# A streamed decoder layer on eight cores: weight reads cut into 4 KB descriptors

## The chip, the cores and the metric

The kernel runs on the 8 cores of one Trainium2 chip. Each core has its own engines (TensorE for matmuls, VectorE, ScalarE, GpSimd, and SyncE, here SP, which issues transfers) and 16 DMA engines that move data between the memory of the chip and the core's on-chip memory. The metric is device time in microseconds of the slowest core, here the median over several executions of the same program. There is no traffic between cores: each computes 32 of the 256 positions of the sequence and reads all weights for itself.

## The reference

One layer of a decoder with d = 2048, 256 positions, float32. All norms are RMS norms; each sub-layer's output is normed and added to the residual.

```python
h = rmsnorm(x, g[0])
proj = h @ w_in[l]                      # 2048 x 7168
aq, ak, av, fz, iv, qz, gz = jnp.split(proj, split_idx, axis=-1)
attn = dilated_attention(...)           # 8 heads of 128, three dilated causal windows
hg = hgrn2(fz, iv, qz, gz, ...)         # 8 heads, gated linear recurrence
x = x + rmsnorm(jnp.concatenate([attn, hg], -1) @ w_out[l], g[1])
cq = rmsnorm(x, g[2]) @ w_cq[l]         # cross-attention, 4 heads of 512, into 256 memory rows
ck, cv = jnp.split(rmsnorm(mem, g[3]) @ w_ckv[l], 2, axis=-1)
x = x + rmsnorm(softmax(cq ck^T) cv @ w_co[l], g[4])
gate, up = jnp.split(rmsnorm(x, g[5]) @ w_gate_up[l], 2, axis=-1)    # 2048 x 11264
x = x + rmsnorm((silu(gate) * up) @ w_down[l], g[6])                 # 5632 x 2048
```

All weights together are about 280 MB, and each core reads all of them once.

## The kernel before, in words

The host lays the weights out in *granules*: a granule is one contiguous block of 128 rows, a row per partition, of 2048 floats (8 KB) each, 1 MB in all. Only the last third of the gate and up weights (w_gu_last) has narrower granules, with rows of 1536 floats (6 KB), 768 KB. The list `stream` has all granules in the order in which TensorE uses them: w_q, w_gz and w_f head by head, then w_k, w_hv, w_av, w_out, w_cq, w_ck, w_cv, w_co, and for the feed-forward part w_gu, a first part of w_down, w_gu_last, and the rest of w_down.

A ring of 11 buffers (`ring`, 11 x 8 KB in each partition) takes the granules in that order. SP runs one long loop over the stream (L285 to L314). For each granule it waits until TensorE has used what stood in the buffer (`granule_used`, L303), then until the granule that stands `on_the_way(g)` places earlier has landed (L307), and issues the transfer (L309). `on_the_way` is 4 for most, 5 for w_gu_last and the part of w_down behind it up to G_DOWN[1], and 3 for the last ten. So 4 transfers are in the queue at any time, and the wait at L307 is the beat of the kernel. The first 11 granules are issued without a wait. Ahead of them SP loads x (L283, two transfers of 1 MB), and on the way it loads three granules of w_out into a part of another buffer (the spare, L297) and the memory rows (L289). The last granule goes in two parts (L313), with rows cut into four runs of 1536 B or 512 B.

TensorE waits for each granule's semaphore and multiplies it with a small operand; the core's 32 positions are all it has, so a granule is used in 1 to 2 us, while the next one takes longer to arrive. In the last 24 granules three extra matmuls (L664) stand behind each. ScalarE issues its own small loads (constants, gains, bias tables) on a second queue. No scheduler orders anything: the order is that of the code, held by semaphores.

The change touches the five transfer calls in SP's loop, at L283, L289, L297 and L309, and one constant.

Of the kernel before, what the change touches and what calls it, by code (L numbers as in the profile page):

```python
# [56 lines left out]
DMA = 16  # L57
RING = 11
SPARE = 3
GRANULE = D  # L60


Q_BY_HEAD = (2, 3, 3, 3, 3, 2, 0, 0)
# [39 lines left out]
def on_the_way(g):  # L103

    if G_END - g <= 10:
        return 3
    return 5 if G_GU[2] <= g < G_DOWN[1] else 4


def trunk(nc, d, beta_dram, out):  # L110
    ctx = ExitStack()
    with ctx:
        def sb(name, shape, dt=F32):
            return ctx.enter_context(nc.sbuf_tensor(name, shape, dt))

        def sem(name):
            return ctx.enter_context(nc.semaphore(name))


        ring = sb("ring", [P, RING, GRANULE])  # L120
        rows = sb("rows", [P, KT, D])
# [42 lines left out]
        g_row_mem = early[0:1, 0:D]  # L164
        spare = early[:, 2560:2560 + SPARE * GRANULE].rearrange("p (n k) -> p n k", n=SPARE)
        tmp = early[:, 2048:2560]
# [20 lines left out]
        granule_landed = [sem(f"granule_landed{i}") for i in range(RING)]  # L187
        spare_landed = [sem(f"spare_landed{i}") for i in range(SPARE)]
        last_landed = [sem("first_part_landed"), sem("second_part_landed")]
        granule_used = sem("granule_used")  # L190
        x_landed = [sem(f"x_landed{t}") for t in range(KT)]
        mem_landed = [sem(f"mem_landed{t}") for t in range(KT)]
# [69 lines left out]
        stream = []  # L262
# [17 lines left out]
        @block.sync  # L280
        def _(sp):
            for t in range(KT):
                sp.dma_start(rows[:, t, :], d["x_rows"][t]).then_inc(x_landed[t], DMA)  # L283
            for g, source in enumerate(stream):
                if g == G_CQ:  # L285

                    sp.wait_ge(rows_summed, 4 * BC)
                    for t in range(KT):
                        sp.dma_start(rows[:, t, :], d["mem_rows"][t]).then_inc(mem_landed[t], DMA)  # L289

                    sp.wait_ge(decay_scored, HEAD_GROUPS)
                    sp.dma_start(g_row_mem, d["g_mem"]).then_inc(g_mem_landed, DMA)
                if g == SPARE_AT:

                    sp.wait_ge(decay_scored, HEAD_GROUPS)
                    for n, later in enumerate(aside):
                        sp.dma_start(spare[:, n, :], stream[later]).then_inc(spare_landed[n], DMA)  # L297
                if g in aside:
                    continue
                n = ring_at[g]  # L300
                if n >= RING:

                    sp.wait_ge(granule_used, ring_order[n - RING] + 1)  # L303
                if n >= RING > on_the_way(g):

                    at, turn = (n - on_the_way(g)) % RING, (n - on_the_way(g)) // RING
                    sp.wait_ge(granule_landed[at], DMA * (turn + 1))  # L307
                if g < G_END - 1:
                    sp.dma_start(ring[:, n % RING, 0:source.shape[-1]], source).then_inc(granule_landed[n % RING], DMA)  # L309
                    continue  # L310

                for part, landed in zip(LAST_PARTS, last_landed):
                    sp.dma_start(ring[:, n % RING, :].rearrange("p (j n) -> p j n", j=TILES)[:, :, part],  # L313
                                 source.rearrange("p (j n) -> p j n", j=TILES)[:, :, part]).then_inc(landed, DMA)  # L314
            sp.wait_ge(res_ready, 3)
            sp.dma_start(out[:, OUT_HALVES[0]], res[:, OUT_HALVES[0]]).then_inc(out_stored, DMA)
            sp.wait_ge(out_stored, 2 * DMA)
# [996 lines left out]
```

## Time and profile before

| | |
|---|---|
| median of 3 runs | 866.74 us (866.6 to 868.17) |
| span of the profiled execution | 859.1 us (cores 854.8 to 859.1) |
| TensorE busy | 612.0 us, 71% |
| VectorE, ScalarE busy | 74.0 and 66.8 us |
| bytes read from memory, per core | 285.34 MB, 332 GB/s over the span |
| DMA in the chain that ended last | 93% |

The profiled execution is one run of the program, and its span, from the first to the last instruction of a core, is 7.6 us shorter than the median of the timed runs. The page is that of core 6 and the answers to queries are of core 3; both have a span of 859.1 us. A busy TensorE isn't TensorE at its peak. The share of a DMA queue is the time that its packets took, as a share of 16 engines times the length of the stretch; a packet that waits for the memory counts as busy.

### The profile page before, as it was taken

How to read it: one execution, taken by the hardware profiler on the slowest of the kernel's cores; microseconds unless marked ns; L12 is line 12 of the kernel's file. 1: busy time of each engine (PE TensorE's matmuls, PEld its weight loads, DVE VectorE, ACT ScalarE, POOL GpSimd, SP SyncE). 2: the span in 40 equal slices, each digit the busy share in tenths (PEclk: the TensorE clock that was granted, in tenths of full speed). 3: DMA queues.
4: the chain of work that ended last, by engine and by line, in shares of the span. 5: the costliest groups of instructions: out<-in, count | busy, mean ns of one | idle time of the engine just before them, and what ended most of it. 6: DMA issues, size and time to landing. Idle time of an engine off the chain costs nothing.

```text
span 859.1 us, 8512 instructions; the slowest of 8 cores (854.8 to 859.1 us)
## 1 busy us (share of the span) xinstructions
PE 612.0 (71%) x3727; PEld 233.6 (27%) x3727; DVE 74.0 (9%) x146; ACT 66.8 (8%) x129; POOL 2.8 (0%) x14
## 2 busy tenths in 40 slices
PE   4997898999567665976656666646666655658786
PEld 1664677787011121711001000100000010002342
DVE  2100057122011100100000000000000000000000
ACT  3200032221030100100010000000000000000000
POOL 1000000000000000000000000000000000000000
PEclk9998999999556777875556555565555565557999
DMA  8999999999999999999999999999999999999996
GB/s 273 337 349 344 326 342 340 341 322 334 343 343 332 332 343 345 341 333 335 341 343 343 331 343 340 347 325 345 339 348 330 343 336 340 336 331 341 341 300 239
DMA packets 42101, 286.41 MB, mean 333 GB/s; under 512 B 4742, under 2 KB 6347, under 8 KB 10444
## 3 DMA queue, kind: packets, MB, share of 16 engines
q1 hardware_dynamic: 41378, 285.37, 98.3%
q8 instruction: 29, 0.48, 0.2%
q10 hardware_dynamic: 688, 0.51, 0.2%
q14 instruction: 6, 0.05, 0.0%
HBM read 285.34 MB, written 0.26 MB: 332 GB/s over the span
## 4 chain that ended last, share of the span: by engine, by line
DMA 93%; PE 5%; SPq 1%; issue 0%; ACT 0%; DVE 0%; DVEq 0%
DMA ring<-in_w_gu 23%; DMA ring<-in_w_down 16%; DMA ring<-in_w_gu_last 10%; DMA ring<-in_w_cq 7%; DMA ring<-in_w_cv 6%; DMA ring<-in_w_co 6%; DMA ring<-in_w_ck 6%; DMA ring<-in_w_q 5%; DMA ring<-in_w_f 4%; DMA ring<-in_w_out 4%; DMA ring<-in_w_av 4%; PE bank L460 3%; DMA ring<-in_w_hv 2%; DMA ring<-in_w_k 1%; SPq L309 1%
## 5 line engine op out<-in xcount | busy, mean ns | idle before, releaser
L657 PE MATMUL bank<-ring,early 128*32 128x512 f32 (+1 forms) x768 | 162.5, 941 | 101.5 <-DMA ring<-in_w_gu 71.9
L360 PE MATMUL bank<-ring,early 128*32 128x512 f32 x600 | 119.8, 891 | 63.3 <-DMA ring<-in_w_down 35.5
L657 PEld LDWEIGHTS bank<-ring,early 128*32 128x32 f32 x768 | 19.4, 137 | 241.4 <-DMA ring<-in_w_gu 166.9
L460 PE MATMUL bank<-h_t,ring 128*128 128x256 f32 x256 | 60.0, 395 | 5.4 <-DMA ring<-in_w_f 5.3
L360 PEld LDWEIGHTS bank<-ring,early 128*32 128x32 f32 x600 | 14.7, 130 | 152.6 <-DMA ring<-in_w_down 73.0
L460 PEld LDWEIGHTS bank<-h_t,ring 128*128 128x128 f32 x256 | 49.9, 197 | 15.9 <-DMA ring<-in_w_f 7.3
L389 PE MATMUL bank<-att_t,rows 128*128 128x128 f32 x320 | 38.6, 283 | 1.6 <-DVE att_t L946 0.6
L389 PEld LDWEIGHTS bank<-att_t,rows 128*128 128x128 f32 x320 | 37.9, 199 | 2.4 <-DVE att_t L946 0.8
L367 PE MATMUL bank<-ring,early 128*32 128x512 f32 x128 | 22.9, 797 | 18.3 <-DMA ring<-in_w_ck 17.5
L664 PE MATMUL bank<-ones,consts 128*128 128x256 f32 x132 | 34.4, 396 | 0.0
L664 PEld LDWEIGHTS bank<-ones,consts 128*128 128x128 f32 x132 | 23.3, 189 | 21.4 <-issue 19.1
L360 PE MATMUL bank<-ring,mix_t 128*32 128x512 f32 x104 | 19.9, 872 | 11.4 <-DMA ring<-in_w_out 11.0
L367 PE MATMUL bank<-ring,wide_t 128*32 128x512 f32 x128 | 20.8, 770 | 10.1 <-DMA ring<-in_w_cv 10.1
L931 ACT ACTIVATE early<-bank 128x512 f32<-128x512 f32 (+1 forms) x3 | 1.7, 562 | 302.3 <-PE bank L657 302.3
L1187 DVE TENSOR_TENSOR early<-bank,early 128x512 f32<-128x512 f32 (+1 forms) x3 | 1.9, 647 | 254.0 <-ACT early L931 254.0
L376 PE MATMUL bank<-h_t,wide_t 128*128 128x256 f32 x96 | 22.6, 385 | 0.0
L980 DVE TENSOR_TENSOR early<-bank,gains 128x512 f32<-128x512 f32 x3 | 2.1, 692 | 202.2 <-ACT q_rows L740 202.2
L376 PEld LDWEIGHTS bank<-h_t,wide_t 128*128 128x128 f32 x96 | 17.6, 190 | 5.6 <-issue 3.6
L338 PE MATMUL bank<-consts,rows 128*128 128x128 f32 x64 | 13.0, 361 | 3.7 <-DVE rows L1008 3.1
L354 PE MATMUL bank<-early,ones 1*128 1x512 f32 x16 | 15.3, 1096 | 0.0
L360 PE MATMUL bank<-ring,h_t 128*32 128x512 f32 x128 | 15.1, 597 | 0.0
L740 ACT ACTIVATE q_rows<-bank 128x512 f32<-128x512 f32 (+1 forms) x5 | 2.3, 468 | 154.8 <-PE bank L360 79.2
(146 smaller groups left out, 298.2 us busy)
## 6 DMA issues: line engine op xcount, KB each, us to landing
ring<-in_w_gu SPq DMA_DIRECT2D x64, 1024.0 KB, 12.3
ring<-in_w_down SPq DMA_DIRECT2D x43, 1024.0 KB, 12.1
ring<-in_w_gu_last SPq DMA_DIRECT2D x32, 768.0 KB, 11.8
ring<-in_w_q SPq DMA_DIRECT2D x16, 1024.0 KB, 13.4
ring<-in_w_cq SPq DMA_DIRECT2D x16, 1024.0 KB, 12.6
ring<-in_w_ck SPq DMA_DIRECT2D x16, 1024.0 KB, 12.2
ring<-in_w_cv SPq DMA_DIRECT2D x16, 1024.0 KB, 12.2
ring<-in_w_co SPq DMA_DIRECT2D x16, 1024.0 KB, 12.3
```

The costliest lines, as they stand in the source:

```text
L309: sp.dma_start(ring[:, n % RING, 0:source.shape[-1]], source).then_inc(granule_landed[n % RING], DMA)
L338: mm = nc.tensor.transpose(turned[at][:, n * P:(n + 1) * P], source, ident)
L354: return nc.tensor.matmul(to, ones[0:1, 0:P], rhs, start=start, stop=stop)
L360: mm = nc.tensor.matmul(tile(to, j), operand, w[:, j * NB:(j + 1) * NB], start=first, stop=last)
L367: mm = nc.tensor.matmul(tile(to, j), operand[:, OWN * j:OWN * (j + 1)], w[:, j * NB:(j + 1) * NB], start=first, stop=last)
L376: mm = nc.tensor.matmul(to[:, 0:SEQ], wide_t[:, c, :], h_t[:, c, :], start=c == 0, stop=c == DC - 1)
L389: mm = nc.tensor.matmul(big[n][:, i * P:(i + 1) * P], rows[:, t, c * P:(c + 1) * P], att_t[:, g % 2, t * P:(t + 1) * P], start=t == 0, sto ...
L460: mm = nc.tensor.matmul(big[1 + h % 2][:, 0:SEQ], w[:, c * P:(c + 1) * P], h_t[:, c, :], start=c == 0, stop=c == DC - 1)
L657: mm = nc.tensor.matmul(tile(to[half], k, width), op_t[:, i, OWN * j:OWN * (j + 1)], w[:, k * width:(k + 1) * width], start=c == 0, stop=c ...
L664: nc.tensor.matmul(big[3][:, 0:SEQ], ident, ones[:, :], start=True, stop=True)
L740: nc.scalar.activation(scratch, source, ACT.Square, accum_out=to_col).then_inc(squared, 1)
L980: nc.vector.tensor_tensor(tmp, y, gains[:, k, :], ALU.mult).then_inc(post_scaled, 1)
```

## The change

Four kinds of reads get an argument that limits one descriptor to 4096 bytes along the last dimension: x, the memory rows, the spare granules and the ring. A row of 8 KB is then two descriptors of 4 KB, a row of 6 KB two of 3 KB. Buffers, order, waits and semaphores stay as they are. The last granule's two parts, the small loads and the stores are as before.

```diff
+READ = 4096
...
             for t in range(KT):
-                sp.dma_start(rows[:, t, :], d["x_rows"][t]).then_inc(x_landed[t], DMA)
+                sp.dma_start(rows[:, t, :], d["x_rows"][t], max_dma_last_dim=READ).then_inc(x_landed[t], DMA)
...
-                        sp.dma_start(rows[:, t, :], d["mem_rows"][t]).then_inc(mem_landed[t], DMA)
+                        sp.dma_start(rows[:, t, :], d["mem_rows"][t], max_dma_last_dim=READ).then_inc(mem_landed[t], DMA)
...
-                        sp.dma_start(spare[:, n, :], stream[later]).then_inc(spare_landed[n], DMA)
+                        sp.dma_start(spare[:, n, :], stream[later], max_dma_last_dim=READ).then_inc(spare_landed[n], DMA)
...
-                    sp.dma_start(ring[:, n % RING, 0:source.shape[-1]], source).then_inc(granule_landed[n % RING], DMA)
+                    sp.dma_start(ring[:, n % RING, 0:source.shape[-1]], source,
+                                 max_dma_last_dim=READ).then_inc(granule_landed[n % RING], DMA)
```

SP's transfers from w_out to the end of the kernel before, by destination, source and shape (partitions x elements of 4 bytes, with a count):

```order
L309 DMA ring<-in_w_out 128x2048 x13
L289 DMA rows<-in_mem_rows 128x2048 x2
L292 DMA early<-in_g_mem 1x2048
L309 DMA ring<-in_w_cq 128x2048 x16
...
L309 DMA ring<-in_w_gu 128x2048 x64
L309 DMA ring<-in_w_down 128x2048 x16
L309 DMA ring<-in_w_gu_last 128x1536 x32
L309 DMA ring<-in_w_down 128x2048 x27
L313 DMA ring<-in_w_down 128x4x384
```

And the same place of the changed kernel:

```order
L310 DMA ring<-in_w_out 128x2x1024 x13
L290 DMA rows<-in_mem_rows 128x2x1024 x2
L293 DMA early<-in_g_mem 1x2048
L310 DMA ring<-in_w_cq 128x2x1024 x16
...
L310 DMA ring<-in_w_gu 128x2x1024 x64
L310 DMA ring<-in_w_down 128x2x1024 x16
L310 DMA ring<-in_w_gu_last 128x2x768 x32
L310 DMA ring<-in_w_down 128x2x1024 x27
L315 DMA ring<-in_w_down 128x4x384
```

The number and the order of the transfers are the same; only the row of 2048 (or 1536) elements has become 2 runs of 1024 (or 768).

## Rows read from the trace of the kernel before

**Rows 1.** The page of the slowest core: head, slices (40 of 21.5 us), packet counts.
```profile
span 859.1 us, 8512 instructions; the slowest of 8 cores (854.8 to 859.1 us)
...
PE 612.0 (71%) x3727; PEld 233.6 (27%) x3727; DVE 74.0 (9%) x146; ACT 66.8 (8%) x129; POOL 2.8 (0%) x14
...
DMA  8999999999999999999999999999999999999996
GB/s 273 337 349 344 326 342 340 341 322 334 343 343 332 332 343 345 341 333 335 341 343 343 331 343 340 347 325 345 339 348 330 343 336 340 336 331 341 341 300 239
DMA packets 42101, 286.41 MB, mean 333 GB/s; under 512 B 4742, under 2 KB 6347, under 8 KB 10444
...
q1 hardware_dynamic: 41378, 285.37, 98.3%
```

**Rows 2.** The page's chain that ended last, shares by engine.
```profile
DMA 93%; PE 5%; SPq 1%; issue 0%; ACT 0%; DVE 0%; DVEq 0%
```

**Rows 3.** The chain in order of time, in w_gu: start us, us, what.
```profile
484.87 12.54 DMA ring<-in_w_gu
...
497.43 0.02 SPq L307
...
497.47 11.61 DMA ring<-in_w_gu
```

**Rows 4.** SP's own waits: waited for, us in total, times, longest us.
```profile
SPq L307 <- DMA ring<-in_w_gu: 171.7, 64, 4.7
...
SPq L309 <- PE bank L444: 0.7, 2, 0.4
```

**Rows 5.** DMA issues: count, KB each, median us to landing.
```profile
ring<-in_w_gu SPq DMA_DIRECT2D x64, 1024.0 KB, 12.2
ring<-in_w_down SPq DMA_DIRECT2D x43, 1024.0 KB, 12.2
ring<-in_w_gu_last SPq DMA_DIRECT2D x32, 768.0 KB, 11.7
```

**Rows 6.** DMA packets and queue q1 from 445 to 625, then from 690 to 760 us.
```profile
DMA packets 8380, 61.06 MB, mean 339 GB/s; under 512 B 931, under 2 KB 931, under 8 KB 931
...
q1 hardware_dynamic: 8375, 60.98, 99.5%
...
DMA packets 4309, 23.55 MB, mean 336 GB/s; under 512 B 480, under 2 KB 480, under 8 KB 4305
...
q1 hardware_dynamic: 4306, 23.51, 99.4%
```

**Rows 7.** The same from 640 to 675, then from 770 to 800 us.
```profile
DMA packets 1624, 11.84 MB, mean 338 GB/s; under 512 B 180, under 2 KB 180, under 8 KB 180
...
q1 hardware_dynamic: 1623, 11.82, 100.1%
...
DMA packets 1387, 10.06 MB, mean 335 GB/s; under 512 B 160, under 2 KB 160, under 8 KB 160
...
q1 hardware_dynamic: 1386, 10.04, 99.2%
```

**Rows 8.** The same from 848.5 to 852 us, the last granule's parts.
```profile
DMA packets 927, 0.89 MB, mean 255 GB/s; under 512 B 34, under 2 KB 925, under 8 KB 925
...
q1 hardware_dynamic: 927, 0.89, 84.3%
```

**Rows 9.** SP's issues at line 309: duration ns min/median/max, first and last start.
```profile
L309 SPq DMA_DIRECT2D ring<-in_w_gu x64: 327/328/328, 434.2 to 629.7; - x64
...
L309 SPq DMA_DIRECT2D ring<-in_w_q x16: 327/328/3527, 1.7 to 80.2; - x16
```

**Rows 10.** Timeline of SP and of ScalarE's queue in the first microseconds: start us, us.
```profile
6.44 2.38 SPq L309 DMA_DIRECT2D ring<-in_w_f  x1
8.87 29.33 SPq L309 DMA_DIRECT2D ring<-in_w_q  x3
...
3.30 0.50 ACTq L759 DMA_DIRECT2D sel<-in_sel  x1
```

## The prediction

> **What bounds the kernel now.** I read the page's head, the chain of waits, SP's own waits, and then the DMA counts of single stretches. The head shows no engine near full: TensorE is 71% busy, the others under 10%, while the slices of DMA share stand at 8 to 9 tenths or more until the last one, at 320 to 349 GB/s after the first two slices [rows 1]. The chain gives DMA 93% of the span and PE 5% [rows 2]. In the gate and up phase it is nothing but weight transfers, each followed by some 0.08 us of SP [rows 3]. SP waits there for a transfer 64 times, 171.7 us in all, while the longest of its five lines on a free ring slot (L309) has 0.7 us [rows 4]. So the ring is never full for want of TensorE: the time is 285 MB divided by the rate of the 16 DMA engines, plus some 6 us at each end. The cores lie between 854.8 and 859.1 us [rows 1], so no single core is the story. The profiled span, 859.1 us, stands 7.6 us under the median of the runs, 866.74; I carry differences of the span over to the median.
>
> **What the change removes, adds and moves.** No instruction is added or moved, no wait changes, and the bytes stay. Every row of a transfer (8 KB, or 6 KB for the narrow granules) goes as two descriptors in place of one. Transfers of 1024 KB: 64 of w_gu and 43 of w_down [rows 5], 16 each of w_q, w_cq, w_ck, w_cv and w_co, 16 of w_out (three of them into the spare), 8 each of w_gz, w_f, w_k, w_hv and w_av, and 2 + 2 of x and memory, 247 in all; and 32 of 768 KB [rows 5]. Each has 128 rows: 31,616 + 4,096. The page agrees: 42,101 - 10,444 = 31,657 packets of 8 KB or more [rows 1], some forty of them other loads. So there are 35,712 descriptors more, 2,232 on each of the 16 engines. The packet count 41,378 of q1 [rows 1] should become 77,090. What one more descriptor costs is no row here, because no large transfer of before goes in 4 KB pieces; it has to be bounded.
>
> *From 8 KB rows of w_gu against 6 KB rows of w_gu_last.* From 445 to 625 us q1 moved 8,375 packets, 931 of them the small ones that end a transfer, in 99.5% of 16 × 180 us: 2,865.6 / 7,444 = 385.0 ns for 8 KB. From 690 to 760 us it is 99.4% of 16 × 70 us for 4,306 - 480 = 3,826 packets: 291.0 ns for 6 KB [rows 6]. A fixed part a and a part by the byte give a = 4 × 291.0 - 3 × 385.0 = 9 ns. The same shows as 339 against 336 GB/s.
>
> *From 8 KB rows of w_down,* which stand on both sides of the 6 KB stretch: from 640 to 675 us, 100.1% of 560 us for 1,443 packets is 388.5 ns; from 770 to 800 us, 99.2% of 480 us for 1,226 packets is 388.4 ns [rows 7]. Then a = 1,164 - 1,165.5 = -1.5 ns, no price at all, perhaps a gain.
>
> *From the smallest packets.* In the last 3.5 us, 893 packets of about 1 KB took 84.3% of 56 us, 52.9 ns each for 997 bytes [rows 8]; at the 47.0 ns per 1000 bytes of the 8 KB rows the bytes alone are 46.9, which leaves a = 6 ns. This is another stretch with a dwindling queue, so I use it only to say that a descriptor is not free for the engine that handles it.
>
> Ends of the sum: 2,232 × 9 ns = +20.1 us, and 2,232 × -1.5 ns = -3.3 us. I take the middle of the two like-for-like readings, a = 3.8 ns: +8.5 us. Why a middle value can be physical: the page's engines are 99 to 100% "busy", but the 385 ns of an 8 KB packet are partly waiting. The same 16 engines show slices from 320 to 349 GB/s [rows 1] with the same packets, so they can go faster than they do on average, and what holds them there is the memory side, shared with something outside this core. When the engine itself has a little more to do per byte, part of that falls into time in which it would have waited.
>
> The Trainium skill, "DMA: Bandwidth & Descriptors", section Bandwidth, names both sides of this: HBM binds at about 358 GB/s per core when a pair of cores streams, and each packet carries a fixed overhead of about 3 cycles inside the engine. By the first the overhead would vanish at this kernel's 340 GB/s and the sum would be 0. By the second alone it would be paid wherever the engine is the limit. The rows stand between.
>
> **SP's issue.** An issue takes 327 to 328 ns in the steady stretch [rows 9], and comes once per transfer, every 3.08 us. If the time went with the descriptors it would be 0.66 us; three more transfers, 9.2 us of work, are in the queue then, so it is hidden. At the start SP issues thirteen transfers without a wait, and there the issue itself is held: 2.38 us for the eleventh at 6.44 us, 3,527 ns for the longest [rows 9, 10]. Ten transfers of 8 + 1 descriptors per engine are issued by then and some 13 of the 90 are done (5 us at 385 ns), which looks like a queue that is full at some eighty; an estimate. With 17 per transfer it would be full after about five transfers. SP then stands longer in an issue, with all of that still queued, so the engines don't run dry; five transfers are also what the narrow stretch keeps on the way. ScalarE's small loads are issued by 3.8 us [rows 10], before it matters. I cost it at nothing; if that cover is gone, the price is one small load's delay, 1 to 3 us at the start.
>
> **The end.** The last granule (L313) keeps its descriptors. The last three whole granules come before it; their share of the sum is in the 2,232. Nothing else lies behind the last landing but some 4 us on TensorE, ScalarE and VectorE, which stays.
>
> Sum: 859.1 + 8.5 = 867.6 us for the span, 866.7 + 8.5 = 875.2 us for the median.
>
> **The rivals.**
> - *Paid in full* (+20 us, 886.9 us). Speaks for it: 339 against 336 GB/s at 6 KB is what a = 9 ns gives. Against: the two w_down stretches have 8 KB rows and yet the pace of the 6 KB ones.
> - *Hidden* (866.7 us, from -1 to +1.5). The memory sets the pace and the engine's own overhead falls into its waits. For it: w_down. Against: the 1 KB packets.
> - *Smaller turns help the shared memory* (faster, about 850 us). One mechanism: while an engine holds 8 KB reads, another one of this or a neighbouring core is starved; with half the turn the stalls spread evenly and the mean pace comes up to that of the good slices. The GB/s row has slices of 343 to 349 [rows 1]; going from 340 to 347 GB/s over the 840 us of streaming is -17 us. It decides if the stall per byte falls by more than the 1.1 ns per KB that a = 9 ns costs. Against it: the 6 KB rows, a step in the same direction, did not go faster than either kind of 8 KB rows by more than the 1.5 ns above. The Trainium skill ("DMA: Bandwidth & Descriptors", sections on SWDGE vs HWDGE vs iDMA and on the iDMA fabric) calls packets of up to 4096 B preferable, and shows about 702 GB/s in total for two cores that both stream 1 MiB transfers with 4 KiB rows, 351 each; by that the time would be near 840 us. No run here shows it yet.
> - *The change doesn't do what it says* (866.7 us): the program has 128x2x1024 where it had 128x2048, so this is unlikely, unless the hardware joins the two halves, which lie back to back on both sides.
>
> **How the numbers follow.** Below 0.2% (1.7 us) a measurement of this kernel can't be told from no change. Partly paid (+3 to +14): 0.33, the forecast. Paid in full (+14 to +21): 0.17. Hidden or not done: 0.22. Smaller turns help: 0.28, from just below 865 to 845. Slower is 0.33 + 0.17 = 0.50, same 0.22, faster 0.28. The range that leaves out 2 in 10 goes from 855 (the better half of the fast cases falls outside) to 888 (the full price with 1 us to spare). The likeliest case alone has 870 to 881.
>
> **What would show it.** Packets of q1 at 77,090, else the change wasn't made. The DMA share of the slices stays at 9: the engines don't idle; if it falls, the queue or SP's issue is the cause. The w_gu stretch goes from 339 to about 336 GB/s; 332 means full price, 339 hidden, over 342 the fast rival. In the time per packet (4 KB) the same stretch should show 194 ns; 192.5 is free, 197 the full price. The chain stays DMA above 90%, and the median time from issue to landing in w_gu goes from 12.2 to 12.3 us. The forecast is wrong if the pace changes by another amount per byte in w_gu than in w_gu_last, if a wait of SP for a slot grows, or if the start (up to 40 us) moves by more than a microsecond by itself.

## The result, and the profile after

The changed kernel takes 878.45 us (median of 4 runs, 876.88 to 881.59) against 866.67 us of the kernel before in the same comparison: 1.0191 times as long by the ratio over the single runs, with a 95% interval of 1.013 to 1.0252. The quotient of the two medians is smaller, 1.0136. So the difference of the medians is 11.8 us, the ratio makes it 16.5 us (11 to 22), and a second comparison, told below, gives 17.3 us (14 to 21). It is slower, as forecast, and by more than the 8.5 us of the sum. Here and below the medians have all runs, while the ratios leave out those in which one half of the chip (cores 0 to 3 or 4 to 7) was over 1% longer than the other at a lower clock, or that lay over 1.5% above the fastest of their kernel.

The page after, of its slowest core (6); the slices are now 21.9 us long:

```profile
span 876.1 us, 8512 instructions; the slowest of 8 cores (870.8 to 876.1 us)
...
PE 638.7 (73%) x3727; PEld 248.9 (28%) x3727; DVE 74.1 (8%) x146; ACT 66.8 (8%) x129; POOL 2.8 (0%) x14
...
PEclk9988888889865577885555555555555555556999
DMA  8999999998999999999999999999999999999996
GB/s 265 343 332 339 329 332 325 307 332 283 327 348 318 345 326 339 321 343 328 335 333 338 340 327 344 326 341 327 343 331 336 329 335 326 329 326 339 335 321 232
DMA packets 77813, 286.41 MB, mean 327 GB/s; under 512 B 4742, under 2 KB 6347, under 8 KB 77772
...
q1 hardware_dynamic: 77090, 285.37, 98.0%
...
DMA 84%; PE 13%; SPq 1%; DVE 1%; issue 1%; ACT 0%; DVEq 0%
```

Beside [rows 1] three things stand out. The packets of q1 are 77,090, to the packet what 35,712 more had to give, with the same bytes, so the change does what it says. The DMA share is as high as it was but for one slice, while the GB/s are lower in most of them: the engines are not idle, they move less. And the chain of core 6 has more of TensorE, 13% against 5% [rows 2]. Such a share varies between the cores, though: on core 3 it was 11% before already and is 10% after.

The pace is read in the quiet stretch of w_gu on core 3, against [rows 6], and then in w_gu_last, now at 700 to 770 us:

```profile
DMA packets 15575, 60.10 MB, mean 334 GB/s; under 512 B 916, under 2 KB 916, under 8 KB 15570
...
q1 hardware_dynamic: 15570, 60.03, 99.9%
...
DMA packets 7886, 22.87 MB, mean 327 GB/s; under 512 B 465, under 2 KB 465, under 8 KB 7883
...
q1 hardware_dynamic: 7883, 22.83, 100.5%
```

With 339 GB/s before, w_gu has 334 now: 16 x 8192 bytes took 386.6 ns and take 392.4, +5.8 ns for one descriptor more. By the packets it is 99.9% of 2,880 us for 15,570 - 916 = 14,654 packets, 196.3 ns for 4 KB, so 392.7 in place of 385.0, +7.7 ns. (The second way counts a little too much, as the records of packets overlap where the share passes 100%.) In w_gu_last 336 became 327 GB/s: 16 x 6144 bytes took 292.6 ns and take 300.6, +8.0 ns. So most of the upper bound, 9 ns, is paid in the streaming stretches. The other cores agree: the mean of the eight in w_gu goes from 339.1 to 333.7 GB/s.

The TensorE in the chain of core 6 is another matter. On core 6 the granted clock of the dense stage differs between the two profiles, first before, then after (columns: TensorE busy, weight loads, VectorE, ScalarE, GpSimd, clock, DMA share, GB/s):

```profile
100.00:160.00 60.00, 56.83 (x538) 42.91 (x538) 27.82 (x69) 14.85 (x23) 0.00 (x0) 1.00 1.00 339
```
```profile
100.00:160.00 60.00, 58.22 (x467) 43.87 (x463) 27.20 (x68) 14.31 (x22) 0.00 (x0) 0.81 0.99 330
200.00:250.00 50.00, 42.26 (x513) 26.11 (x516) 7.42 (x15) 4.52 (x11) 0.00 (x0) 0.86 0.95 312
```

After, the granted clock of this core stands at 0.81 through the whole stretch. In the trace's clock record it does so from 46 to 208 us without a break; it is a level of its own, between the 1.0 and the 0.5 (2.4 and 1.2 GHz) of the rest of the record. TensorE gets through 467 matmuls in 60 us where it had done 538, the ring fills up, and SP waits for a slot, as its waits on core 6 show (before, the longest such entry of that core had 0.8 us):

```profile
SPq L310 <- PE bank L520: 19.1, 6, 6.8
```

The DMA share falls to 0.95 and the pace to 312 GB/s. Cores 0 to 3 of the same profile kept the clock; core 3 from 100 to 160 us:

```profile
100.00:160.00 60.00, 55.78 (x523) 42.63 (x523) 27.17 (x68) 14.84 (x23) 0.00 (x0) 0.97 1.00 327
```

Core 3 went from 859.1 to 873.7 us (cores 0 to 2 by 16.8, 12.9 and 13.0 us), core 6 from 859.1 to 876.1. So 13 to 17 us belong to the descriptors, and in this run the lower clock of cores 4 to 7 put 2.6 us on top (medians of the two halves: 871.7 and 874.3 us). The profile of the kernel before has no core at 0.81. Most of its timed runs do have some with a low clock, as the next section shows, and this is why differences of the slowest core understate the price.

### The profile page after: what moved, and what is told of

The parts are those of the page before. It is cut to its first block, busy times and chain, and to the rows that moved or that the text cites. A ratio compares the mean times of both kernels' runs of the same rounds, so it can differ in the third digit from the quotient of the medians.

```text
span 876.1 us, 8512 instructions; the slowest of 8 cores (870.8 to 876.1 us)
## 1 busy us (share of the span) xinstructions
PE 638.7 (73%) x3727; PEld 248.9 (28%) x3727; DVE 74.1 (8%) x146; ACT 66.8 (8%) x129; POOL 2.8 (0%) x14
## 3 DMA queue, kind: packets, MB, share of 16 engines
q1 hardware_dynamic: 77090, 285.37, 98.0%
## 4 chain that ended last, share of the span: by engine, by line
DMA 84%; PE 13%; SPq 1%; DVE 1%; issue 1%; ACT 0%; DVEq 0%
DMA ring<-in_w_gu 23%; DMA ring<-in_w_down 16%; DMA ring<-in_w_gu_last 10%; DMA ring<-in_w_cq 6%; DMA ring<-in_w_cv 6%; DMA ring<-in_w_ck 6%; DMA ring<-in_w_co 6%; DMA ring<-in_w_q 4%; PE bank L462 4%; DMA ring<-in_w_gz 3%; DMA ring<-in_w_out 3%; PE bank L391 3%; PE bank L378 2%; DMA ring<-in_w_f 1%; PE bank L520 1%; SPq L310 1%
## 5 line engine op out<-in xcount | busy, mean ns | idle before, releaser
L659 PE MATMUL bank<-ring,early 128*32 128x512 f32 (+1 forms) x768 | 166.1, 961 | 104.2 <-DMA ring<-in_w_gu 76.4
L362 PE MATMUL bank<-ring,early 128*32 128x512 f32 x600 | 122.2, 907 | 65.3 <-DMA ring<-in_w_down 36.4
L462 PE MATMUL bank<-h_t,ring 128*128 128x256 f32 x256 | 69.0, 438 | 1.4 <-DMA ring<-in_w_f 1.4
L462 PEld LDWEIGHTS bank<-h_t,ring 128*128 128x128 f32 x256 | 55.8, 221 | 14.9 <-DMA ring<-in_w_f 3.0
L391 PE MATMUL bank<-att_t,rows 128*128 128x128 f32 x320 | 41.3, 296 | 1.1 <-DVE att_t L948 0.6
L391 PEld LDWEIGHTS bank<-att_t,rows 128*128 128x128 f32 x320 | 40.6, 211 | 1.8 <-DVE att_t L948 0.8
L369 PE MATMUL bank<-ring,early 128*32 128x512 f32 x128 | 23.5, 823 | 17.1 <-DMA ring<-in_w_ck 16.3
L378 PE MATMUL bank<-h_t,wide_t 128*128 128x256 f32 x96 | 24.7, 411 | 0.0
L362 PE MATMUL bank<-ring,mix_t 128*32 128x512 f32 x104 | 16.3, 739 | 7.4 <-DMA ring<-in_w_out 7.4
L362 PE MATMUL bank<-ring,h_t 128*32 128x512 f32 x128 | 17.7, 689 | 0.0
L340 PEld LDWEIGHTS bank<-consts,rows 128*128 128x128 f32 x64 | 10.9, 201 | 10.5 <-issue 5.6
## 6 DMA issues: line engine op xcount, KB each, us to landing
ring<-in_w_down SPq DMA_DIRECT2D x43, 1024.0 KB, 12.5
ring<-in_w_ck SPq DMA_DIRECT2D x16, 1024.0 KB, 12.3
ring<-in_w_co SPq DMA_DIRECT2D x16, 1024.0 KB, 12.3
```

The lines of the kernel that those rows point to most:

```text
L340: mm = nc.tensor.transpose(turned[at][:, n * P:(n + 1) * P], source, ident)
L362: mm = nc.tensor.matmul(tile(to, j), operand, w[:, j * NB:(j + 1) * NB], start=first, stop=last)
L369: mm = nc.tensor.matmul(tile(to, j), operand[:, OWN * j:OWN * (j + 1)], w[:, j * NB:(j + 1) * NB], start=first, stop=last)
L378: mm = nc.tensor.matmul(to[:, 0:SEQ], wide_t[:, c, :], h_t[:, c, :], start=c == 0, stop=c == DC - 1)
L391: mm = nc.tensor.matmul(big[n][:, i * P:(i + 1) * P], rows[:, t, c * P:(c + 1) * P], att_t[:, g % 2, t * P:(t + 1) * P], start=t == 0, sto ...
L462: mm = nc.tensor.matmul(big[1 + h % 2][:, 0:SEQ], w[:, c * P:(c + 1) * P], h_t[:, c, :], start=c == 0, stop=c == DC - 1)
```

## The experiments

### How many descriptors, and which

Four kernels ran together on one chip. The first doubles the number again.

```diff
-READ = 4096
+READ = 2048
```

> READ = 2048: each 8 KB row in four descriptors, each 6 KB row in four of 1.5 KB, so three descriptors more per row than before, 6,696 on each engine in place of 2,232. Theory A (each descriptor costs its engine a fixed time, and the waiting for memory stays the same per byte): the price is three times that of the 4 KB kernel, whose streaming part grew by 13 to 17 us of span, so +40 to +52 us, and the w_gu stretch falls from 334 to about 323 GB/s; the time of a 2 KB packet is 84 ns plus a quarter of the wait of an 8 KB one (about 19 ns), 103 ns. Theory B (the memory takes the overhead into its waits up to a point): less than three times, +20 to +35 us. Theory C (the price is one of the boundary at 8 KB or of a queue that is too short for the number of transfers on the way): at 33 descriptors per transfer the queue holds only some two and a half transfers, the engines run dry at times, the DMA share falls under 97% and the time grows by more than 60 us.

Measured: 917.47 us, 1.0605 times before (1.0567 to 1.0643), +52.4 us. Its w_gu stretch on core 3, 445 to 625 us:

```profile
DMA packets 28723, 57.10 MB, mean 317 GB/s; under 512 B 867, under 2 KB 867, under 8 KB 28719
...
q1 hardware_dynamic: 28719, 57.04, 100.9%
```

100.9% of 2,880 us for 27,852 packets is 104.3 ns for 2 KB. The whole price is 52.4 us for 6,696 descriptors, 7.8 ns each. That is proportional to the number and falls at the upper edge of theory A; the pace, 317 GB/s, is under the 323 it had, and in this stretch a descriptor costs 9.0 ns. Theory B is out: nothing is absorbed up to a point. Theory C is out too: though a transfer now has 33 entries per engine, the DMA share stays at 100%.

The second puts 4 KB only at the start, the third only behind it.

```diff
 # start4k
-                                 max_dma_last_dim=READ).then_inc(granule_landed[n % RING], DMA)
+                                 max_dma_last_dim=READ if n < RING else 2 * READ).then_inc(granule_landed[n % RING], DMA)
 # steady4k
+                                 max_dma_last_dim=2 * READ if n < RING else READ).then_inc(granule_landed[n % RING], DMA)
```

(In the first, x has 4 KB as well and the memory and spare reads have 8 KB; in the second it is the other way round.)

> 4 KB descriptors only for x and the first 11 granules (13 transfers, 1,664 descriptors, 104 per engine); everything from the twelfth ring granule on goes in 8 KB. Theory A: 104 x 6.5 to 9 ns = +0.7 to +0.9 us, no change that can be told from before (866.7). Theory D (the start pays: SP's issues are held for 6.6 us apiece there, and TensorE reaches its dense stage late): a good part of the 4 KB kernel's loss, +4 to +8 us, is there.

> The complement: x and the first 11 granules in 8 KB, all later ones in 4 KB (2,128 descriptors more per engine). Theory A: 95% of the 4 KB kernel's loss, +13 to +16 us, and the w_gu stretch at 334 GB/s as there. Theory D: only +6 to +10 us, with w_gu still at 334.

> The 4 KB kernel once more on the same chip as the three others, to compare with them: +12 to +17 us, w_gu at 334 GB/s, and 159 ns for a 4 KB packet that doesn't wait. If the granted clock of TensorE is alike on both dies this time, the slice from 160 to 250 us should hold its rate on all cores (330 GB/s rather than 312 to 319).

| kernel | descriptors more per engine | ratio to before (95%) | us | ns each |
|---|---|---|---|---|
| 4 KB at the start alone | 104 | 1.0025 (0.9997 to 1.0052) | +2.2 | not told from zero |
| 4 KB behind the start | 2,128 | 1.0197 (1.0156 to 1.0238) | +17.1 | 8.0 |
| 4 KB everywhere, again | 2,232 | 1.0200 (1.0160 to 1.0240) | +17.3 | 7.8 |
| 2 KB everywhere | 6,696 | 1.0605 (1.0567 to 1.0643) | +52.4 | 7.8 |

The us are the ratio times 866.6 us. By its interval the 4 KB kernel's price lies between 6.2 and 9.3 ns, the 2 KB kernel's between 7.3 and 8.3. The second and third kernel cost a little more than the 16 and 17 us that they were given at most, and their w_gu stretch has 332 and 333 GB/s (mean of the cores), not 334. The loss is behind the start, so theory D falls. It had something to look at: SP's issues there are held longer, up to 7.33 us for one, while 3.53 us was the longest before [rows 9]. On core 3 of the changed kernel:

```profile
4.84 6.79 SPq L310 DMA_DIRECT2D ring<-in_w_q  x3
11.67 7.33 SPq L310 DMA_DIRECT2D ring<-in_w_gz  x1
19.04 3.70 SPq L310 DMA_DIRECT2D ring<-in_w_f  x1
```

SP is held while work is still queued: the DMA share of the first 40 us on this core is 0.94 in both kernels. In the steady stretch an issue takes

```profile
L310 SPq DMA_DIRECT2D ring<-in_w_gu x64: 367/368/368, 442.0 to 640.5; - x64
```

368 ns in place of 328 [rows 9], hidden behind three queued transfers. As for the clock, the kernel with 4 KB at the start alone, whose loads in the dense stage are those of before, has 0.81 from 45 to 204 us on cores 4 and 5 and from about 150 to 249 us on cores 6 and 7 (0.70 to 0.703 over the span), and cores 0 to 3 never have it (0.718 to 0.722). In the repeat of the changed kernel it is cores 2 and 3, in the 2 KB kernel cores 6 and 7. So the clock in that stage falls on one part of the chip or another from run to run, whatever the descriptors are. What makes it fall wasn't looked into.

What this costs can be read from the spans of all cores in all runs of this comparison, split by the mean clock over the span at 0.705. In the kernel before the cores above it took 857.4 us on average and those below it 863.2, 5.8 us more, and 12 of its 13 runs had cores below 0.70. In the repeat of the 4 KB kernel it is 876.1 and 878.2 us. In the 2 KB kernel's profile cores 6 and 7, at 0.81 from 45 to 204 us, took 913.7 and 912.2 us, no more than the other six (911.8 to 916.5): with slower transfers TensorE has more slack. So the slower kernels lose less to the clock, and the slowest core understates what a descriptor costs. Between the undisturbed cores the three kernels with 4 KB behind the start, 4 KB everywhere and 2 KB lie 17.8, 18.7 and 56.5 us above before (for the last, the mean of all its cores), which is 8.4 ns per descriptor in each of the three.

### The stream by itself, on eight cores and on one

The disputed cost alone: a kernel with SP's loop and no compute. Each core reads the gate and up weights three times, 264 transfers of 1 MB, and stores a piece of x; nothing of the layer is computed.

```diff
+            for n, at in enumerate(order):
+                if n >= ON_THE_WAY:
+                    old = n - ON_THE_WAY
+                    sp.wait_ge(landed[old % RING], DMA * (old // RING + 1))
+                sp.dma_start(ring[:, n % RING, :], w[at], max_dma_last_dim=READ).then_inc(landed[n % RING], DMA)
```

with READ 8192 or 4096 and 8 cores or 1.

> No compute at all: each of the 8 cores reads the 88 MB of gate and up weights three times as 264 transfers of 1 MB in 8 KB descriptors, four on the way, and stores a piece of x as the output. If the waits of the engines come from the memory alone, the pace is that of the kernel's w_gu stretch, 340 GB/s, about 815 us for the stream. If they come from TensorE or the rest of the kernel at the same on-chip memory, the pace is higher.

> The same in 4 KB descriptors, 2,112 more on each engine. Theory A (7.7 ns for each, as the two whole kernels showed): +16 us. Theory B (the memory sets the pace once nothing else stands in the way): 0 to +5 us. Against the page of the 8 KB stream: 334 GB/s or 340.

> The 8 KB stream on one core, the other seven idle. If the waits are contention for the memory that neighbouring cores share, they vanish: nearly all packets take 309 ns, which was the most frequent time in the trace of the kernel before, 264 x (8 x 309 + 9) ns = 655 us, 423 GB/s. If they belong to the core itself: 340 GB/s, 815 us.

> The 4 KB stream on one core. Without contention the engine's own price stands bare: 2 x 159 ns in place of 309, +9 ns for each of 2,112 descriptors, +19 us (674 us, 411 GB/s). Theory A says that this 9 ns is paid alone and nearly as fully with eight cores; theory B says that it is paid alone and hidden with eight.

| | 8 KB | 4 KB | difference | per descriptor (2,112 more) |
|---|---|---|---|---|
| 8 cores | 825.3 us | 841.1 us | +15.8 us | 7.5 ns |
| 1 core | 674.39 us | 693.98 us | +19.6 us | 9.3 ns |

One timed run each, so the last digit isn't firm; the spans agree (819.6 to 823.5, mean 821.2, against 834.7 to 839.3, mean 837.6 us; 672.6 against 692.2). The stretch from 300 to 500 us, eight cores at 8 KB (core 6) and 4 KB (core 0), then one core at 8 KB and 4 KB:

```profile
DMA packets 9326, 67.91 MB, mean 340 GB/s; under 512 B 1037, under 2 KB 1037, under 8 KB 1037
```
```profile
DMA packets 17418, 67.16 MB, mean 336 GB/s; under 512 B 1022, under 2 KB 1022, under 8 KB 17418
```
```profile
DMA packets 11596, 84.41 MB, mean 422 GB/s; under 512 B 1293, under 2 KB 1293, under 8 KB 1293
```
```profile
DMA packets 21249, 81.92 MB, mean 410 GB/s; under 512 B 1249, under 2 KB 1249, under 8 KB 21249
```

The reader sees two separate costs. From one core to eight the pace drops from 422 to 340 GB/s without any compute: the engines' waits come from what the cores share, not from TensorE. From 8 KB to 4 KB it drops from 422 to 410 on one core: 16 x 8192 bytes take 310.6 and 319.7 ns, 9.1 ns for the descriptor. And with eight cores, where the waits are, 7.5 of those 9.3 ns are still paid. Two cores and 200 us are a small sample, too: from 100 to 800 us the mean of the eight cores is 341.9 and 334.8 GB/s, 8.2 ns for a descriptor. Overhead and waits add up; the one hides between a tenth and a fifth of the other, which single runs can't tell from nothing.

The records of the single packets show the two parts side by side. At every size one duration is by far the most frequent, which is taken here for that of a packet that doesn't wait; the rest take longer. On one core alone even the means are near it, 313.6 ns at 8 KB and 163.6 at 4 KB. Over the cores of each profile:

| packet | most frequent | share of the packets with it | mean | where |
|---|---|---|---|---|
| 2 KB | 84 ns | 88% | 104.0 ns | 2 KB kernel |
| 3 KB | 121 ns | 83% | 149.7 ns | 4 KB kernel |
| 4 KB | 159 ns | 79% | 196.8 ns | 4 KB kernel |
| 6 KB | 234 ns | 71% | 289.8 ns | before |
| 8 KB | 309 ns | 62% | 385.8 ns | before |
| 16 KB | 611 ns | 42% | 764.7 ns | 16 KB kernel of the next part |

Two packets of 4 KB take 318 ns where one of 8 KB takes 309, and four of 2 KB take 336: 9 ns for each further one. The wait above that is 77 ns per 8 KB before, 76 in the 4 KB kernel and 80 in the 2 KB kernel: the same per byte, which is theory A. The 4-byte packets that end a transfer take 9 ns too.

The Trainium skill ("HBM Reference", section Specifications (TRN2)) says that a core alone streams at about 425 GB/s, and that with both cores of a pair each gets about 358. The trace agrees on the first (422) and is somewhat under the second (340). A fixed ceiling of that kind would have hidden the descriptors, and they were not hidden. Nor did the 4 KB pieces bring the 351 GB/s per core that the Trainium skill ("DMA: Bandwidth & Descriptors", section on the iDMA fabric) has for two cores, half of its 702: with eight it is 335.

### The other direction: one descriptor for 16 KB

The host lays two neighbouring granules side by side, so that a partition's row is 16 KB in memory and on the chip. SP issues 2 MB transfers, two on the way, in a ring of 10 buffers; the last 9 granules go singly.

```diff
-RING = 11
+RING = 10
+READ = 16384
...
+                    sp.dma_start(ring[:, n % RING:n % RING + 2, :].rearrange("p a b -> p (a b)")[:, 0:cols], pair_source(m),
+                                 max_dma_last_dim=READ).then_inc(granule_landed[m % (RING // 2)], DMA)
```

The control has READ = 8192 and is the same otherwise.

> The other direction. The host lays two neighbouring granules of the ring side by side, so that a partition's row is 16 KB (14 or 12 KB around the narrow granules), and SP issues 2 MB transfers into a ring of 10 buffers (5 pairs), two pairs on the way; the last 9 granules go singly as before. One descriptor for each 16 KB row: 130 pairs or so x 128 / 16 = about 1,050 descriptors per engine fewer than before. Theory A: 1,050 x 7.7 to 9 ns = 8 to 9.5 us less than the same layout in 8 KB descriptors, w_gu at 343 GB/s against 340. Theory E (the fixed part is one of the transfer or of the boundary, not of the descriptor, or longer descriptors wait more): no difference, or slower. Against the kernel before, the ring of 10 and the doubled beat may cost a few us by themselves.

> The same layout, ring and transfers, in 8 KB descriptors (7 or 6 KB around the narrow granules): as many descriptors as the kernel before. The control for the 16 KB kernel. If the ring of 10 and the 2 MB beat cost nothing, it is within 2 us of before (866.7).

Measured: 869.96 us (ratio 1.0022, 0.9987 to 1.0056) and, for the control, 877.21 us (1.0153, 1.012 to 1.0186). The 16 KB rows are 1.3% better than their control by the two ratios, some 11 us for 132 x 8 = 1,056 descriptors fewer, 10.7 ns each; the error of the difference is about 4 us, and the medians of all runs are only 7.3 us apart, 6.9 ns each. Chance in the clock has a part in it: in the two profiles four of the eight cores of the 16 KB kernel have 0.81 in the dense stage, and six of the control's. The pace behind that stage, from 434 to 800 us, is freer of it: 341.3 and 337.7 GB/s (mean of the cores), 8.2 ns for each descriptor. In w_gu (445 to 625 us, core 3), 16 KB first, then the control:

```profile
DMA packets 4261, 61.97 MB, mean 344 GB/s; under 512 B 479, under 2 KB 479, under 8 KB 479
```
```profile
DMA packets 7910, 61.03 MB, mean 339 GB/s; under 512 B 464, under 2 KB 464, under 8 KB 464
```

Theory A holds in this direction as well, and 339 GB/s for 8 KB rows in 2 MB transfers shows that it isn't the size of the transfer (before has 337.9 GB/s from 434 to 800 us). What the layout gives here it loses elsewhere: the control, expected within 2 us of before, is 1.5% over it. That part is lost in the first third, where the page of the control has

```profile
PEclk9987887789976587797555765575655668777999
DMA  9999998699999999999999999999999999999997
GB/s 281 343 322 325 325 327 278 210 324 320 325 340 344 345 329 340 342 303 329 340 339 345 335 340 339 334 341 339 335 339 343 342 335 340 330 341 347 344 311 240
```

210 GB/s and a DMA share of 6 tenths in the eighth slice: the ring is full there, because TensorE is behind, with one buffer less, two at a time to give back, and a lower clock than in the profile of before. How much is each wasn't separated.

So the last pair of kernels leaves the first 121 granules as they were and pairs only the 142 after them.

```diff
+SLOTS = 10
+FIRST_PAIRED = 121
+PAIRED = FIRST_PAIRED + 142
...
+                if n < FIRST_PAIRED:
+                    if n >= RING:
+                        sp.wait_ge(granule_used, ring_order[n - RING] + 1)
+                        wait_landed(sp, n - on_the_way(g))
+                    sp.dma_start(ring[:, n % RING, :], d["w_early"][n]).then_inc(granule_landed[n % RING], DMA)
+                    continue
```

> The first 121 ring granules are loaded as in the kernel before (8 KB rows, ring of 11, four on the way), where TensorE has its dense stages; the 142 after them (from inside w_co to the end but for the last ten) go as 71 pairs with one 16 KB (or 12 KB) descriptor per partition, 2 MB transfers in 5 double buffers, two on the way. 71 x 128 / 16 = 568 descriptors per engine fewer than before. Theory A at 7.7 ns: -4.4 us against before and against its own 8 KB control, about -0.5%, and the stretch of w_gu at 345 GB/s. Theory E (long descriptors gain nothing by themselves): as before. If the 2 MB beat costs something even where TensorE has slack, both kernels of this pair lie above before by that.

> The same with two descriptors per pair and partition (8 KB, or 6 KB): the control. As many descriptors as the kernel before; theory A has it within 1 us of before if the 2 MB beat costs nothing there, w_gu at 340 GB/s.

Measured: 865.0 us (1.0007, 0.9978 to 1.0036) and 869.2 us for the control (1.0062, 1.0037 to 1.0087). Between them 0.55%, 4.7 us for 568 descriptors, 8.4 ns each, where 4.4 us was expected; the error of this difference is about 3 us, so it says little on the size. In w_gu the 345 and 340 GB/s that were expected are 344 and 340 on the better cores, but two cores of either profile fell off (331 and 327; 336 and 335), and the means of the eight are 340.0 and 339.0. Against before, -4.4 us was expected of the 16 KB kernel and nothing of the control. Both missed: the control is not level with before but costs 5.4 us, and the gain only pays for it. The page of the 16 KB kernel shows a full ring again before any pair is issued (DMA share 8, 261 GB/s in the eighth slice), with a clock of 8 tenths:

```profile
PEclk9988888889975587875555655555556566676999
DMA  8999999898999999999999999999999999999997
GB/s 279 345 349 341 337 342 345 261 335 291 325 348 345 349 324 345 346 347 328 339 339 339 336 331 335 319 306 314 341 338 347 334 337 343 345 344 352 343 316 247
```

The profiles say where it is not lost: from 434 to 800 us, in pairs, the control has 338.7 GB/s (mean of the cores) and before 337.9, so the 2 MB beat is free there. From 100 to 250 us, before any pair is issued, it has 321.2 against 337.0. That is the pace of the cores with 0.81 in the kernel with 4 KB at the start alone (320 to 327 GB/s in the same stretch, the others 336 to 337), and all eight cores of the control have 0.81 for at least half of it. But the timed runs of before have cores with a low clock as well, so how much of the 5.4 us this explains isn't shown. Whether the early part of the weights, which lie in one array in the order of the stream here, has a part in it stays open. No version tried here beats the kernel before.

## Why the prediction was right or wrong, point by point

- *The bound* was right in the main: the time is bytes over the pace of the DMA engines. But "the ring is never full for want of TensorE" holds for the profile only; in the timed runs a core of before with a low clock takes 5.8 us more. And the 7.6 us between the profiled span and the median, carried over as a constant, are not one: each timed run on record stands 1.8 us above the span of its slowest core, and the profile was a run without a low clock. Two slips change nothing: SP takes 0.06 us between two transfers in [rows 3] and not 0.08, and 320 to 349 GB/s leaves out the last two slices (300 and 239).
- *What changes*: 35,712 packets more, exactly, from four transfer calls (the text ahead of the prediction says five). *SP's issue* grew from 328 to 368 ns and not to 656, and costs nothing; *the start* costs nothing that can be told (+2.2 us, interval -0.3 to +4.5).
- *The price of a descriptor* is the term that was mis-sized: a = 3.8 ns, +8.5 us, against 7.7 ns and 17.3 us in the repeated comparison (16.5 us in the first). Both ends were right, and the value lay near the upper one. The step that failed is the middle between 9 ns (w_gu against w_gu_last) and -1.5 ns (w_gu_last against w_down). The w_down stretches are 35 and 30 us long and differ from w_gu by 1% with rows of the same 8 KB [rows 6, 7]. That is as much as the whole effect looked for, so they could say nothing on it. Nor was the 9 ns more than luck as it was read: the same sum on the other seven cores of that trace gives 9.4 to 29.5 ns, mean of the eight 19. Four times one time less three times another turns an error of 1% in either into 12 ns. The price could be read from that trace in another way: the most frequent packets of 6 KB and 8 KB take 234 and 309 ns, and 4 x 234 - 3 x 309 = 9 ns. After the change w_down has 336 and 332 GB/s on core 3 where [rows 7] has 338 and 335, a difference too small for stretches of this length to size.
- *The reason given for a middle value* failed with it. Waiting for memory and overhead of the engine add up; eight cores pay 7.5 to 8.2 ns of the 9.1 to 9.3 that one core pays, and the wait per byte stays what it was. The third reading, 6 ns at 1 KB packets [rows 8], was closer than the mean of the other two.
- *The marks*: w_gu went to 334 GB/s, in the repeat to 333, between the 336 of the forecast and the 332 of the full price; a 4 KB packet takes 196.3 ns on core 3, nearer 197 than 194; from issue to landing in w_gu it takes 12.5 us, not 12.3. *Paid in full*, a rival with a chance of 0.17, describes the case better than the likeliest one with 0.33, though the measured median, 878.45 us, lies in the latter's span of +3 to +14 us and the ratio's 16.5 us in the former's.
- *Chain above 90%* missed: 84%, since TensorE came into the chain of core 6 with a lower granted clock. The mark was a weak one: in the kernel before the chain had between 86% and 96% DMA, depending on the core. A wait of SP for a slot grew on core 6 to 19.1 us, which was a sign of being wrong; it comes with the clock and not with the descriptors, since core 3 has at most 1.6 us of it. The prediction took TensorE's slack in the dense stage for safe.
- *Smaller turns help* and *hidden* fell, the first by the stream on eight cores (335 against 342 GB/s).

## What to carry to other kernels

If a kernel streams with its DMA engines always busy, count descriptors: each one costs its engine a fixed few nanoseconds (8 to 9 here, on a 4 KB descriptor some 4% of its time), even when the engines spend a fifth of their time waiting for the shared memory. Prefer the longest contiguous rows that the layout gives, but watch the slack in the ring: the layout that gained 11 us by its 16 KB rows had lost 13 us first. To find a 1% effect in a trace, don't extrapolate from the mean pace of single stretches, since two of the same kind differ by 1% on their own; use all cores, and look at the packets that don't wait. And compare cores with the same granted clock: the slowest core mixes two effects.

## What the runs showed of the hardware that was not expected

- The time of a packet that doesn't wait is 84, 121, 159, 234, 309 and 611 ns at 2, 3, 4, 6, 8 and 16 KB: some 9 ns for the packet and the rest by the byte. In whole kernels an extra descriptor cost 8.4 ns at 4 KB and at 2 KB between undisturbed cores (7.8 by the slowest core), and one saved at 16 KB gave 8.2 ns by the pace of the paired stretch.
- One core alone streams at 422 GB/s and each of eight at 342, with no compute in either; contention and descriptor overhead are nearly additive.
- With more descriptors per transfer SP is held for up to 7.33 us in one issue at the start, yet in the steady stretch the issue takes only 40 ns more for twice as many.
- The granted clock of the dense stage can stand at 0.81 for some 160 us, on one part of the chip or another from run to run (0.81 and 1.00 for the same stretch of core 6). Where it does the ring fills, and the core takes 5.8 us more in the kernel before, 2 us in the 4 KB kernel, and nothing that can be seen in the 2 KB kernel.
